# One input for the weights of K and the own transposed x, brought by six loads

## The edit

Host and kernel get one input, `first`, in which every row holds 272 values of kz and then 288 of xo for each k tile. It lies in SBUF over the place of xt_hi and what follows. Six loads bring k tile 0, 1, 2 and 3, 4 and 5, 6, 7. The rounding of kz and its low part go by these parts, and TensorE waits by them. The first two ScalarE writes of xt_hi wait until the last reader of kz_raw, which makes wk_lo, is done.

```diff
@@ -77,8 +77,9 @@
 NU = len(UNIT_NAMES)
 RING = 3
 XN_RAW = 4
-PARTS = 4
-PART_K = KT // PARTS
+PART_AT = (0, 1, 2, 4, 6, 7, 8)
+PARTS = len(PART_AT) - 1
+KX = KZ + XO
 B_WARM, WARM_UPS = 1, 16
 EXP_LN = "natural_log_exp_and_others"
 
@@ -137,7 +138,7 @@
     return n and TAPS_STEP_ONE + (n - 1) * (NTAPS - TAPS_STEP_ONE) // (NP - 1)
 
 
-def hybrid_block(nc, x_nat, x_tr, x_own_tr, w_kz, w_units, gain1, w_gate_up, b_gate, gla_g, conv_w, conv_b, cn_g,
+def hybrid_block(nc, x_nat, x_tr, first, w_units, gain1, w_gate_up, b_gate, gla_g, conv_w, conv_b, cn_g,
                  cn_b, gain2, gain_f, out):
     with ExitStack() as ctx:
         place = {}
@@ -174,7 +175,7 @@
         k_end = sb("k_end", [P, PAIRS, P])
 
         KB = 1024
-        kz_raw = over("xn_raw", "kz_raw", [P, KT, KZ])
+        first_raw = over("xt_hi", "first_raw", [P, KT, KX])
         fac = over("xn_raw", "fac", [P, 2 * NL + 2 * PAIRS, P], F32, 8 * KB + 512)
         halo_nat = over("xn_raw", "halo_nat", [P, D_MODEL], F32, 12 * KB)
         ke = over("xn_raw", "ke", [P, NL, PAIRS, P], F32, 17 * KB + 512)
@@ -201,7 +202,6 @@
         cn_tmp = sb("cn_tmp", [P, CT, OWN])
         own_kz_hi = over("mix_hi", "own_kz_hi", [P, KT, KZ], F32R)
         own_kz_lo = over("mix_hi", "own_kz_lo", [P, KT, KZ], F32R, KT * KZ * 4)
-        xo_raw = over("mix_hi", "xo_raw", [P, KT, XO], F32, 2 * KT * KZ * 4)
         gn_tmp = over("cn_tmp", "gn_tmp", [P, HEADS, OWN])
 
         w_raw = sb("w_raw", [P, RING, D_MODEL])
@@ -265,8 +265,7 @@
         acc = ctx.enter_context(nc.psum_tensor("acc", [P, 8, 512], F32))
 
 
-        kz_ld = [sem(f"kz_ld{i}") for i in range(PARTS)]
-        xo_ld = [sem(f"xo_ld{i}") for i in range(PARTS)]
+        first_ld = [sem(f"first_ld{i}") for i in range(PARTS)]
         consts_ld = sem("consts_ld")
         g1_ld = sem("g1_ld")
         own_ld = [sem(f"own_ld{t}") for t in range(TT + 1)]
@@ -412,6 +411,16 @@
             slot = UNIT_AT[name, i] % RING
             return w_hi[:, slot, :], w_lo[:, slot, :]
 
+        kz_raw, xo_raw = first_raw[:, :, 0:KZ], first_raw[:, :, KZ:KX]
+
+        def part(i):
+
+            return slice(PART_AT[i], PART_AT[i + 1])
+
+        def part_of(k):
+
+            return max(i for i in range(PARTS) if PART_AT[i] <= k)
+
         def cols(k, w=P):
             return slice(k * w, (k + 1) * w)
 
@@ -459,11 +468,9 @@
                 sp.dma_start(xn_raw[:, n % XN_RAW, :], x_nat[tile_of(n)]).then_inc(xn_ld[n % XN_RAW], 16)
 
             for i in range(PARTS):
-                c = slice(i * PART_K, (i + 1) * PART_K)
-                sp.dma_start(kz_raw[:, c, :], w_kz[:, c, :]).then_inc(kz_ld[i], 16)
+                sp.dma_start(first_raw[:, part(i), :], first[:, part(i), :]).then_inc(first_ld[i], 16)
                 if i == 0:
                     sp.dma_start(g1_col[:, :], gain1).then_inc(g1_ld, 16)
-                sp.dma_start(xo_raw[:, c, :], x_own_tr[:, c, :]).then_inc(xo_ld[i], 16)
             for u in range(RING):
                 load_unit(u)
             for t in range(TT):
@@ -582,7 +589,7 @@
 
             for i in range(PARTS - 1):
                 pool.wait_ge(okz_hi, i + 1)
-                c = slice(i * PART_K, (i + 1) * PART_K)
+                c = part(i)
                 nc.gpsimd.tensor_tensor(own_kz_lo[:, c, :], kz_raw[:, c, :], own_kz_hi[:, c, :].bitcast(F32),
                                         ALU.subtract).then_inc(okz_lo, 1)
 
@@ -704,6 +711,8 @@
                 act.wait_ge(xt_ld[n % 2], 16 * (n // 2 + 1))
                 if n >= 2:
                     act.wait_ge(k_pe, n - 1)
+                else:
+                    act.wait_ge(wk_lo_ok, KT)
                 nc.scalar.activation(xt_hi[:, n % 2, :], xt_raw[:, n % 2, :], ACT.Copy).then_inc(xt_hi_ok, 1)
 
             def xn_high(n):
@@ -769,7 +778,7 @@
 
             act.wait_ge(g1_ld, 16)
             for k in range(KT):
-                act.wait_ge(xo_ld[k // PART_K], 16)
+                act.wait_ge(first_ld[part_of(k)], 16)
                 nc.scalar.activation(xo_hi[:, k, :], xo_raw[:, k, :], ACT.Identity,
                                      scale=g1_col[:, k:k + 1]).then_inc(xo_hi_ok, 1)
             w_high("q", 0)
@@ -1196,8 +1205,8 @@
 
 
             for i in range(PARTS):
-                c = slice(i * PART_K, (i + 1) * PART_K)
-                dve.wait_ge(kz_ld[i], 16)
+                c = part(i)
+                dve.wait_ge(first_ld[i], 16)
                 nc.vector.tensor_copy(own_kz_hi[:, c, :], kz_raw[:, c, :]).then_inc(okz_hi, 1)
                 if i == 0:
                     dve.wait_ge(g1_ld, 16)
@@ -1205,7 +1214,7 @@
                     dve.wait_ge(okz_hi, PARTS)
                     nc.vector.tensor_tensor(own_kz_lo[:, c, :], kz_raw[:, c, :], own_kz_hi[:, c, :].bitcast(F32),
                                             ALU.subtract).then_inc(okz_last, 1)
-                for k in range(i * PART_K, (i + 1) * PART_K):
+                for k in range(PART_AT[i], PART_AT[i + 1]):
                     dve.wait_ge(xo_hi_ok, k + 1)
                     nc.vector.scalar_tensor_tensor(out=xo_lo[:, k, :], in0=xo_raw[:, k, :], scalar=g1_col[:, k:k + 1],
                                                    in1=xo_hi[:, k, :].bitcast(F32), op0=ALU.mult,
@@ -1585,8 +1594,8 @@
             for n in range(WARM_UPS):
                 nc.tensor.transpose(acc[:, B_WARM + n // 4, cols(n % 4)], ident[:, :], ident[:, :])
             for k in range(KT):
-                if k // PART_K < PARTS - 1:
-                    pe.wait_ge(okz_lo, k // PART_K + 1)
+                if part_of(k) < PARTS - 1:
+                    pe.wait_ge(okz_lo, part_of(k) + 1)
                 else:
                     pe.wait_ge(okz_last, 1)
                 pe.wait_ge(xo_lo_ok, k + 1)
@@ -1882,7 +1891,7 @@
                     ins.then_inc(down_pe, 1)
 
 
-INPUTS = ["x_nat", "x_tr", "x_own_tr", "w_kz", "w_units", "gain1", "w_gate_up", "b_gate", "gla_g", "conv_w", "conv_b",
+INPUTS = ["x_nat", "x_tr", "first", "w_units", "gain1", "w_gate_up", "b_gate", "gla_g", "conv_w", "conv_b",
           "cn_g", "cn_b", "gain2", "gain_f"]
 
 
@@ -1913,8 +1922,8 @@
              "up": column_units(a["w_mlp_in"].reshape(D_MODEL, D_FF)),
              "down": a["w_mlp_out"].reshape(FF, P, D_MODEL)}
     w_kz = np.concatenate([w_in[:, OFF_K:OFF_V], w_in[:, OFF_A:OFF_C]], axis=1)
-    shared = {"w_kz": np.ascontiguousarray(w_kz.reshape(KT, P, KZ).transpose(1, 0, 2)),
-              "w_units": np.ascontiguousarray(np.stack([parts[n][i] for n, i in STORED])),
+    w_kz = w_kz.reshape(KT, P, KZ).transpose(1, 0, 2)
+    shared = {"w_units": np.ascontiguousarray(np.stack([parts[n][i] for n, i in STORED])),
               "gain1": by_partition(a["norm1_g"].reshape(D_MODEL)), "w_gate_up": a["w_gate_up"].reshape(RANK, KEY),
               "b_gate": a["b_gate"].reshape(1, KEY), "gla_g": by_partition(a["gla_norm_g"].reshape(DV)),
               "conv_w": by_partition(a["conv_w"].reshape(TAPS, CONV_CH)),
@@ -1931,7 +1940,7 @@
         before = tokens[:NP * P].reshape(NP, P, KT, P).transpose(0, 3, 2, 1).reshape(NP, P, D_MODEL)
         own = tokens[SEQ - XO:].reshape(XO, KT, P).transpose(2, 1, 0)
         in_maps.append({"x_nat": tokens.reshape(SEQ // P, P, D_MODEL), "x_tr": np.ascontiguousarray(before),
-                        "x_own_tr": np.ascontiguousarray(own), **shared})
+                        "first": np.concatenate([w_kz, own], axis=2), **shared})
 
     nc = bacc.Bacc("TRN2", target_bir_lowering=False, num_devices=CORES)
     args = [nc.dram_tensor(n, in_maps[0][n].shape, mybir.dt.from_np(in_maps[0][n].dtype), kind="ExternalInput").ap()
```

## The computation

```python
xn = rmsnorm(h, norm1_g[l])
proj = jnp.einsum('bsd,de->bse', xn, w_in[l])
q = proj[..., OFF_Q:OFF_K]...          # gated linear attention
k = proj[..., OFF_K:OFF_V]...
...
z = proj[..., OFF_A:OFF_C]             # low-rank input of the decay gate
c_in, c_gate = ...                     # convolution branch
...
h = h + jnp.einsum('bse,ed->bsd', mixed, w_out[l])
ff = jnp.square(jax.nn.relu(jnp.einsum('bsd,df->bsf', rmsnorm(h, norm2_g[l]), w_mlp_in[l])))
h = h + jnp.einsum('bsf,fd->bsd', ff, w_mlp_out[l])
return rmsnorm(h, final_norm_g)
```

## The kernel as it stood

| | before |
|---|---|
| median of 3 runs | 423.29 us (422.0 to 426.2) |
| profiled execution, its own time | 421.69 us |
| its span on the slowest core (core 4) | 420.0 us |
| spans of the 8 cores | 415.1 to 420.0 us |
| TensorE busy | 396.2 us, 94% |
| VectorE, ScalarE, GpSimd busy | 64%, 61%, 43% |
| DMA moved | 71.17 MB, mean 169 GB/s |
| loads of kz: x4, 272 KB each, to landing | 7.9 us |
| loads of xo: x4, 288 KB each, to landing | 8.0 us |
| loads of weight units: x94, 512 KB each, to landing | 4.4 us |

### One profiled run, no edit

The page is one execution under the profiler, slowest core; times in us unless marked ns, Lnnn a source line. Parts: engine busy times, 40 slices in busy tenths (PEclk is TensorE's granted clock), DMA queues, the critical chain, the costliest instruction groups (busy, mean ns, idle before and its releaser), DMA issues.

```text
span 420.0 us, 7031 instructions; the slowest of 8 cores (415.1 to 420.0 us)
## 1 busy us (share of the span) xinstructions
PE 396.2 (94%) x2566; PEld 355.3 (85%) x2566; DVE 267.0 (64%) x526; ACT 256.1 (61%) x418; POOL 179.7 (43%) x145
## 2 busy tenths in 40 slices
PE   5999989599999999899989899999999999999993
PEld 5899978498889999788568899999999888888882
DVE  1727899678889989759355776767777432332234
ACT  2568797578988875469453666656666533344434
POOL 3866473277878888700002222242224224223323
PEclk9799999889999999999999999999999999999999
DMA  7975694544445521165634486765565665666632
GB/s 169 324 181 170 174 294 137 150 151 151 147 155 163 165 76 50 52 201 142 252 108 150 117 181 231 227 189 167 194 185 172 195 201 198 170 207 190 190 101 101
DMA packets 21206, 71.17 MB, mean 169 GB/s; under 512 B 3170, under 2 KB 3220, under 8 KB 21172
## 3 DMA queue, kind: packets, MB, share of 16 engines
q1 hardware_dynamic: 21172, 70.72, 56.1%
HBM read 69.66 MB, written 1.05 MB: 168 GB/s over the span
## 4 chain that ended last, share of the span: by engine, by line
PE 73%; DMA 8%; ACT 7%; DVE 5%; POOL 4%; issue 2%; SPq 0%; POOLq 0%; ACTq 0%; DVEq 0%
PE acc L112 23%; PE acc L114 22%; PE acc L113 22%; DMA w_raw<-w_units 4%; POOL w_lo L525 2%; ACT w_hi L672 2%; DMA xo_raw<-x_own_tr 2%; DMA xn_raw<-x_nat 1%; DVE w_lo L1030 1%; PE acc L1830 1%; ACT xn_hi L715 1%; PE acc L1696 1%; DVE mt_lo L1319 1%; PE acc L1499 1%; ACT junk L725 1%
## 5 line engine op out<-in xcount | busy, mean ns | idle before, releaser
L672 ACT ACTIVATE w_hi<-w_raw 128x1024 fp32r<-128x1024 f32 x94 | 99.1, 1057 | 90.4 <-PE acc L114 72.1
L1030 DVE TENSOR_TENSOR w_lo<-w_raw,w_hi 128x1024 fp32r<-128x1024 f32 x64 | 79.4, 1243 | 84.4 <-ACT w_hi L672 84.3
L525 POOL TENSOR_TENSOR w_lo<-w_raw,w_hi 128x1024 fp32r<-128x1024 f32 x30 | 75.2, 2505 | 130.6 <-ACT w_hi L672 130.6
L112 PE MATMUL acc<-hT_hi,w_hi 128*128 128x256 f32 x240 | 68.3, 284 | 0.0
L113 PE MATMUL acc<-hT_lo,w_hi 128*128 128x256 f32 x240 | 68.0, 284 | 0.0
L114 PE MATMUL acc<-hT_hi,w_lo 128*128 128x256 f32 x240 | 68.0, 283 | 0.0
L1018 DVE SCALAR_TENSOR_TENSOR acc<-u_sb,cw_col,acc 128x256 f32<-128x256 f32 x116 | 50.9, 481 | 0.0
L112 PE MATMUL acc<-w_hi,ff_hi 128*128 128x512 f32 x128 | 49.9, 390 | 0.0
L113 PE MATMUL acc<-w_lo,ff_hi 128*128 128x512 f32 x128 | 49.9, 390 | 0.0
L114 PE MATMUL acc<-w_hi,ff_lo 128*128 128x512 f32 x128 | 49.9, 390 | 0.0
L114 PEld LDWEIGHTS acc<-hT_hi,w_lo 128*128 128x128 f32 x240 | 46.1, 192 | 0.0
(11 more groups left out here) (260 smaller groups left out, 893.1 us busy)
## 6 DMA issues: line engine op xcount, KB each, us to landing
w_raw<-w_units SPq DMA_DIRECT2D x94, 512.0 KB, 4.4
xt_raw<-x_tr SPq DMA_DIRECT2D x14, 512.0 KB, 3.9
xn_raw<-x_nat SPq DMA_DIRECT2D x14, 512.0 KB, 4.0
xo_raw<-x_own_tr SPq DMA_DIRECT2D x4, 288.0 KB, 8.0
kz_raw<-w_kz SPq DMA_DIRECT2D x4, 272.0 KB, 7.9
own_nat<-x_nat SPq DMA_DIRECT2D x2, 512.0 KB, 10.2
h_sb<-x_nat SPq DMA_DIRECT2D x2, 512.0 KB, 10.2
out<-hn SPq DMA_DIRECT2D x4, 256.0 KB, 2.3
```

Of the source, the lines that this page charges most:

```text
L112: nc.tensor.matmul(out, w_hi, x_hi, start=first, stop=False)
L525: nc.gpsimd.tensor_tensor(w_lo[:, slot, :], w_raw[:, slot, :], w_hi[:, slot, :].bitcast(F32), ALU.subtract).then_inc(w_lo_ok[slot], 1)
L672: nc.scalar.activation(w_hi[:, slot, :], w_raw[:, slot, :], ACT.Copy).then_inc(w_hi_ok, 1)
L1030: nc.vector.tensor_tensor(w_lo[:, slot, :], w_raw[:, slot, :], w_hi[:, slot, :].bitcast(F32), ALU.subtract).then_inc(w_lo_ok[slot], 1)
```

## A guess before measuring

The loads were taken to set the pace of the first 24 us. Gate 0 comes some 0.5 us earlier, part lost again in the ring of weight slots: 423.3 - 0.4 = 422.9 us, range 420.6 to 425.6.

## Timing with the edit

Run time stayed within half a per cent, up by 0.45%.

The change made the kernel a little slower: 424.25 us (median of 20 runs) against 422.16 us (20 runs), a ratio of 1.0045 with a 95% interval of 1.0025 to 1.0065. By the ratio that is about 1.9 us. The ratio and its interval leave out executions in which one die ran at a lower clock, so they differ a little from the medians, which lie 2.1 us apart.

A forecast was written before the change was run, and what follows sets the result against it.

The forecast's parts named there:

- The step that failed: Low part of gate 0: made after a load landing at 19.16 us, which holds any earlier win unless loads are quicker.
- the 1.34 us of k tiles 2 and 3: GpSimd's time on k tiles 2 and 3, coming behind the cast instead of beside it, in the sum reaching 12.3 us.
- A second misreading: Behind the last k tile: TensorE already waits 0.4 us for the low part of gate 0.
- Loads quicker by half a microsecond: Opening loads: two of six have rows twice as long; 1.12 MB at 365 instead of 272 GB/s saves 1.0 us, half counted.
- the ring of weight slots: Behind gate 0: part of its 0.5 us gain is lost again here, leaving 0.4 us.
- K tiles 2 and 3 start 0.5 us late: Opening: kz lands with xo at 10.31 us, cast and low part follow, so start at 12.3 us instead of 11.81.
- An earlier full clock, worth up to 1 us: TensorE in the opening: first products some 2 us earlier may bring the full clock earlier, worth up to 1 us.
- The granted clock of 0.50: TensorE from 9 to 15 us: stands at a granted clock of 0.50 (1.2 GHz).
- The way to the other side: Opening: TensorE idles between small parts, falls to half clock, k tiles 2 to 7 late, q slips 1.5 us: 424.8 us.

## Review

### Why the prediction was wrong

The prediction was 422.9 us against an expected 423.3 for the kernel before, that is 0.4 us faster. The kernel became 1.9 us slower (ratio 1.0045, interval 1.0025 to 1.0065).

**The main cause.** The split into six parts gives GpSimd five low parts to make before its other work instead of three, and the last of them, that of k tile 6, waits for a later load. GpSimd works in a fixed order, so the seven level masks and two memsets behind it slide, and with them the low part of the weight unit gate 0: its start moves from 20.9 to 23.6 us (median of the cores). TensorE waits 1.6 to 2.3 us for it, where it waited 0.4 us at most before, and on four of eight cores its clock falls behind the wait. Moving gate 0's low part ahead of the two memsets, with all else of the change kept, gave 420.83 us, 0.9984 times the kernel before (0.9948 to 1.0019), which took 421.48 us beside it. Putting 2.6 us of memsets ahead of it in the kernel before gave 424.24 us, 1.0058 times (1.0029 to 1.0088).

**The step that failed** is "made after a load that lands at 19.16 us. Whatever the first products win is held there unless the loads themselves are quicker". It took the load for what sets the time of gate 0's low part, and so gave the change nothing to lose there. On the core it was read from, ScalarE had rounded the unit at 20.22 us (19.16 + 1.06), and GpSimd began the low part at 20.90 us, straight from a memset of 0.97 us that began at 19.85. The last to be ready was GpSimd's own queue. That could be read before: on five of the other seven cores too GpSimd came to it straight from its own work, and it waited for the rounded unit on two, for 1.0 and 2.8 us. The prediction costed each new low part against the products that it feeds (the 1.34 us of k tiles 2 and 3) and never asked what stands behind the last of them.

**A second misreading stands in the same sentence**, that TensorE already waits 0.4 us for gate 0. On core 4, where it was read, that wait came much later, ahead of a weight unit of v. TensorE's own timeline of the kernel before, first the start of gate 0, then the wait:

```profile
23.83 0.30 PE L112 MATMUL acc<-xo_hi,w_hi 128*128 128x288 f32 x1
...
54.89 0.50 PE L112 MATMUL acc<-w_hi,xo_hi 128*128 128x512 f32 x1 [0.43 <-POOL w_lo L525]
```

Gate 0's low part was done there at 23.29 us (20.90 + 2.39), so it had 0.5 us of slack. Only cores 0 and 7 waited for it, for 0.3 and 0.4 us. The delay of 2.7 us ate that slack, and the rest became the wait.

**Loads quicker by half a microsecond: right in kind, too small.** The rounding of gate 0 starts at a median of 19.0 us before and 18.1 us after (over the seven cores where its row stands alone), 0.9 us earlier instead of 0.5. The DMA queue sent 20,884 packets instead of 21,172 for the same 70.72 MB. With the one input in four loads of two k tiles each it starts at 17.2 us, 1.8 us earlier: the split with its four single-tile loads gives part of the gain back. How much would be lost again in the ring of weight slots, which the sum counted at 0.1 us, no run shows. None of it reached the end, as GpSimd and not the load was last.

**K tiles 2 and 3 start 0.5 us late: right in kind and nearly in size, and without weight.** By the medians of the eight cores they start at 11.8 us instead of 11.4. ScalarE could begin on their part of xo 0.5 us earlier (9.5 instead of 10.0 us), and making the low part behind the load cost more than that. It did not reach q, which starts at a median of 18.1 us in both kernels.

**An earlier full clock, worth up to 1 us: did not come.** At the slower pace the 48 products of k and z start 0.23 us apart, at the faster one 0.13. Counted so, a median of 19 went at the slower pace after the change and of 12 to 13 before. The granted clock of 0.50 that the prediction read held for core 4; on cores 1 and 5 of the kernel before nearly all 48 went at the faster pace.

**The way to the other side.** The prediction named 424.8 us by small parts between which TensorE idles and falls to half clock, so that k tiles 2 to 7 start late and q 1.5 us late. The size came near by luck. The first steps are in part in the rows (0.4 us late, more products at the slower pace), but q started no later, so the loss did not come by this way. With the same six loads and k tile 6's low part moved to VectorE the kernel took 420.96 us, 0.9979 times the kernel before (0.9956 to 1.0002).

What stays open is whether the change without the wait is worth anything. The three kernels that have the one input and start gate 0 no later than the kernel before (22.6 to 24.3 us, against 22.9 to 24.6) lie at 0.9979 to 0.9984, each with an interval that reaches 1.

### What to carry to other kernels

When a change cuts work into more parts, list everything that stands behind the last part on each in-order engine, and find the first item there that another engine waits for; the price is that item's delay less its slack (here 2.7 us less 0.5 on core 4 before), and then the clock if TensorE goes idle. To find the slack, look at what the producer did just before it began: idle until an input came, or busy with its own queue. Look also at when a wait in a table of sums took place: the same line and the same releaser can belong to another unit. Work that nobody needs soon, such as the memsets here, belongs behind the item that is waited for.

### What the runs showed of the hardware

**A wait of about 2 us may or may not take the clock.** In the changed kernel TensorE idled for 1.6 to 2.3 us on every core. On four the granted clock over 24 to 32 us was 0.79, on four 1.00, with waits of 2.0 to 2.2 us in the first group and 1.6 to 2.3 us in the second. The first group came 1.1 to 2.5 us later out of the opening. With 2.6 us of memsets added in the kernel before, two cores waited 2.85 us each, and the clock was 1.00 on one and 0.79 on the other. So the length of the wait alone does not decide it.

**VectorE and GpSimd take longer beside each other.** The seven masks took 3.25 us with k tile 6's low part on VectorE, 3.7 us (median; 2.5 to 4.5) before, 4.6 to 4.8 us in the changed kernel and up to 5.45 us with four loads. Core 4 of the changed kernel, first the masks by their line, then VectorE's work over the same time:

```profile
L602 POOL TENSOR_SCALAR_AFFINE_SELECT lvl_mask<-lvl_mask x7: 298/526/1307, 15.7 to 19.7; 128x64 f32<-128x64 f32 x7
```

```profile
12.45 2.03 DVE L1219 SCALAR_TENSOR_TENSOR xo_lo<-first_raw,g_col,xo_hi 128x288 fp32r<-128x288 f32 x2
...
16.72 1.26 DVE L1039 TENSOR_TENSOR w_lo<-w_raw,w_hi 128x1024 fp32r<-128x1024 f32 x1
18.14 1.26 DVE L1039 TENSOR_TENSOR w_lo<-w_raw,w_hi 128x1024 fp32r<-128x1024 f32 x1 [0.16 <-ACT w_hi L679]
```

A mask takes 0.53 us in the middle, but the longest took 1.31 us, about as long as one of VectorE's w_lo beside it. In the other direction two xo_lo took 2.03 us while GpSimd made a low part of 1.56 us; in the kernel before a pair took 0.95 us at 7.70 us, where GpSimd was idle. The Trainium skill, page "SBUF — State Buffer", section "Who interferes with whom", says that a VectorE instruction with two inputs in SBUF contends with a GpSimd instruction that reads SBUF, and not with one that only writes it. These rows agree: the memset of ke, which only writes, took 1.60 us in the kernel before although a w_lo of VectorE ran beside it from 18.97 us on. No run here took the overlap away by itself, so how much of the 2.7 us delay of gate 0 is due to it, rather than to the later start of the masks, is read from the rows and not shown.
